# Sliding-window attention inside a two-layer trunk: half of the scaling of probabilities to GpSimd, a quarter of the PSUM copies to VectorE

**Profiler page.** The page is one execution under the profiler, slowest core; times in us unless marked ns, Lnnn a source line. Parts: engine busy times, 40 slices in busy tenths (PEclk is TensorE's granted clock), DMA queues, the critical chain, the costliest instruction groups (busy, mean ns, idle before and its releaser), DMA issues.

```text
span 1111.5 us, 16760 instructions
## 1 busy us (share of the span) xinstructions
PE 1092.0 (98%) x5658; PEld 875.8 (79%) x5658; DVE 887.6 (80%) x1245; ACT 737.4 (66%) x953; POOL 128.2 (12%) x91
## 2 busy tenths in 40 slices
PE   8999999999999999999999999999999999999997
PEld 7888888768888888888688866776888888888785
DVE  5593797378999999999866479637999999999886
ACT  6583322348878778787565469446877878787665
POOL 0000000010212212120000000002121212211000
PEclk9999999999999999999999999999999999999999
DMA  9883223337999999998851210433999999999632
GB/s 360 321 306 148 77 77 136 149 125 273 363 399 380 389 375 383 387 377 345 338 197 42 111 39 20 171 114 140 359 386 382 382 390 378 395 370 397 252 148 75
DMA packets 49732, 290.45 MB, mean 261 GB/s; under 512 B 7583, under 2 KB 7839, under 8 KB 20368
## 3 DMA queue, kind: packets, MB, share of 16 engines
q1 hardware_dynamic: 38064, 254.86, 59.3%
q0 software_dynamic: 11472, 34.64, 8.9%
q10 hardware_dynamic: 144, 0.26, 0.1%
HBM read 271.38 MB, written 26.48 MB: 268 GB/s over the span
## 4 chain that ended last, share of the span: by engine, by line
PE 91%; DVE 5%; DMA 2%; ACT 1%; issue 1%; SPq 0%; POOLq 0%; DVEq 0%; ACTq 0%
PE psum L602 86%; PE psum L941 2%; DVE arena L2693 2%; DVE arena L2706 1%; PE psum L985 1%; DMA arena<-yscr 1%; DMA yscr<-arena,cur 1%; PE psum L855 1%; PE psum L688 1%; DMA raw<-w_dense_dram 0%; DVE wlo L1963 0%; DVE h L2535 0%; DVE h L2527 0%; PE psum L1190 0%; PE psum L1323 0%
## 5 line engine op out<-in xcount | busy, mean ns | idle before, releaser
L1959 DVE TENSOR_TENSOR wlo<-raw,whi 128x2048 fp32r<-128x2048 f32 x200 | 455.8, 2289 | 50.0 <-ACT whi L1407 38.1
L602 PE MATMUL psum<-whi,ahi 128*128 128x512 f32 x1088 | 429.6, 398 | 2.7 <-ACT whi L1407 2.1
L602 PE MATMUL psum<-wlo,ahi 128*128 128x512 f32 x1088 | 421.5, 391 | 1.2 <-DVE wlo L1963 0.6
L602 PE MATMUL psum<-whi,alo 128*128 128x512 f32 x1088 | 417.4, 391 | 0.0
L1407 ACT ACTIVATE whi<-raw 128x2048 fp32r<-128x2048 f32 x200 | 382.7, 1914 | 39.9 <-PE psum L602 39.9
L602 PEld LDWEIGHTS psum<-whi,ahi 128*128 128x128 f32 x1088 | 204.4, 188 | 47.1 <-issue 4.1
L602 PEld LDWEIGHTS psum<-whi,alo 128*128 128x128 f32 x1088 | 204.7, 188 | 43.9
L602 PEld LDWEIGHTS psum<-wlo,ahi 128*128 128x128 f32 x1088 | 204.9, 189 | 41.5 <-issue 1.1
L1407 ACT ACTIVATE arena<-psum 128x512 f32<-128x512 f32 (+3 forms) x145 | 80.2, 564 | 99.7 <-PE psum L602 75.0
L1407 ACT ACTIVATE ahi<-psum 128x384 fp32r<-128x384 f32 (+2 forms) x138 | 66.8, 517 | 99.6 <-PE psum L941 39.8
L2803 POOL DMA_INDIRECT arena<-vscr,cur x32 | 68.2, 2131 | 373.8 <-DVE cur L2412 325.2
(11 more groups left out here) (228 smaller groups left out, 891.7 us busy)
## 6 DMA issues: line engine op xcount, KB each, us to landing
raw<-w_moe_dram SPq DMA_DIRECT2D x192, 1024.0 KB, 8.5
raw<-w_dense_dram SPq DMA_DIRECT2D x34, 1024.0 KB, 9.6
yscr<-arena POOLq DMA_DIRECT2D x2, 4096.0 KB, 22.3
arena<-yscr SPq DMA_DIRECT2D x6, 1024.0 KB, 7.9
vscr<-arena POOLq DMA_DIRECT2D x8, 512.0 KB, 3.2
arena<-x_dram SPq DMA_DIRECT2D x4, 512.0 KB, 12.6
h<-x_dram SPq DMA_DIRECT2D x4, 512.0 KB, 8.7
arena<-w_proj_dram POOLq DMA_DIRECT2D x2, 1024.0 KB, 7.8
```

What stands on the lines that cost most here:

```text
L602: return nc.tensor.matmul(o, l, r, start=start, stop=stop, **kw)
L1959: tt(wlo[:, b % SPL, :], raw[:, b % RAW, :], halves(whi[:, b % SPL, :]), ALU.subtract).then_inc(lo_ready, 1)
```

**Starting point.**

| what | value |
|---|---|
| time, median of 3 runs (range) | 1112.76 us (1111.39 to 1113.78) |
| profiled execution, its time and its span | 1113.44 us, 1111.5 us |
| busy over the span: TensorE, VectorE, ScalarE, GpSimd | 98%, 80%, 66%, 12% |
| chain that ended last: TensorE, VectorE | 91%, 5% |
| busy from 655.8 to 690.6 us (34.80 us): TensorE, VectorE, ScalarE, GpSimd | 33.31, 34.37, 34.75, 0.53 us |
| granted TensorE clock there | 1.00 of full speed |

**Computes.**

```python
    s = jnp.einsum('bnqkgd,bnskd->bkgnqs', q, kk).astype(jnp.float32) * scale
    ...
    s = jnp.where(mask, s, -jnp.inf)
    sink = sinks.astype(jnp.float32).reshape(C_KV_HEADS, C_GROUP)[None, :, :, None, None, None]
    m = jnp.maximum(jnp.max(s, axis=-1, keepdims=True), sink)
    e = jnp.exp(s - m)
    probs = e / (jnp.sum(e, axis=-1, keepdims=True) + jnp.exp(sink - m))
    o = jnp.einsum('bkgnqs,bnskd->bnqkgd', probs.astype(vv.dtype), vv)
    return o.reshape(bsz, t, D_MODEL) @ w_out + b_out
```

**Change tried.** In `normalise` VectorE scales heads 0 and 1 of a quad, and GpSimd, released by the reciprocal, heads 2 and 3. In quads of odd number, VectorE copies the second bank of turned probabilities in place of ScalarE, between `mask_max` of quad w+2 and `normalise` of quad w+1. TensorE's waits follow; three semaphores of the first layer are used again. GpSimd's load of the output bias stands behind its scaling of quad 14.

```diff
+        t_den, t_prob2, t_pTd = g_sig, g_silu, g_qdec
...
+        def copied(w, j):
+
+            if w % 2 and j:
+                return t_pTd, HEADS + w // 2 + 1
+            return t_pTc, w // 2 * 3 + w % 2 * 2 + j + 1
...
             def prob_T(u):
                 w, j = u // 2, u % 2
-                pe.wait_ge(t_prob, 2 * u + 2)
-                if u >= 2:
-                    pe.wait_ge(t_pTc, u - 1)
+                pe.wait_ge(*((t_prob, 2 * w + 2) if j == 0 else (t_prob2, HEADS + 2 * w + 2)))
+                if w >= 1:
+                    pe.wait_ge(*copied(w - 1, j))
...
-                pe.wait_ge(t_pTc, 2 * w + 2)
+                pe.wait_ge(*copied(w, 0))
+                pe.wait_ge(*copied(w, 1))
...
                 pT_copy(2 * w)
-                pT_copy(2 * w + 1)
+                if w % 2 == 0:
+                    pT_copy(2 * w + 1)
...
-                link(nc.vector.reciprocal(rden, ST2[:, 1, 4 * w:4 * w + 4]))
-                for k in range(4):
+                nc.vector.reciprocal(rden, ST2[:, 1, 4 * w:4 * w + 4]).then_inc(t_den, 1)
+                dve.wait_ge(t_den, HEADS + w + 1)
+                for k in range(2):
                     pr = soft(w)[:, k, first_key(w // 4):KEYS]
                     ts(pr, pr, rden[:, k:k + 1], None, ALU.mult).then_inc(t_prob, 1)
+
+            def pT_copy(w):
+
+                dve.wait_ge(t_pT, 2 * w + 3)
+                if w >= 2:
+                    dve.wait_ge(t_pv, w - 1)
+                a = first_key(w // 4)
+                nc.vector.tensor_copy(
+                    probs_T(w)[:, 1, :].rearrange("p (a b) -> p a b", a=2)[:, :, a:],
+                    PS[3][:, :].rearrange("p (a b) -> p a b", a=2)[:, :, a:]).then_inc(t_pTd, 1)
...
                     mask_max(w + 2, 1)
+                if w % 2:
+                    pT_copy(w)
                 if 1 < w < QUADS - 1:
                     normalise(w + 1)
...
-                    pool.wait_ge(t_s, QUADS)
-                    pool.dma_start(area(AR_BO, D), bout).then_inc(s_consts, 16)
+                    ST2 = area(AR_ST2, 4, 64)
+                    for w in range(QUADS):
+                        pool.wait_ge(t_den, HEADS + w + 1)
+                        for k in range(2, 4):
+                            pr = soft(w)[:, k, first_key(w // 4):KEYS]
+                            nc.gpsimd.tensor_scalar(pr, pr, ST2[:, 2, 4 * w + k:4 * w + k + 1], None,
+                                                    ALU.mult).then_inc(t_prob2, 1)
+                        if w == QUADS - 2:
+                            pool.wait_ge(t_s, QUADS)
+                            pool.dma_start(area(AR_BO, D), bout).then_inc(s_consts, 16)
```

More of the change, by code:

```diff
@@ L1360, in out1_before @@
                     if q == 1:
-                        pe.wait_ge(t_pTc, 2 * QUADS)
+                        pe.wait_ge(*copied(QUADS - 1, 0))
+                        pe.wait_ge(*copied(QUADS - 1, 1))
                     if q == 2:
```

**Forecast.** VectorE, with ScalarE as full, was taken to bound the attention: two quads from 6.50 to about 6.0 us, 2.5 us over some five pairs, counted as 2.0 after start and end costs, giving 1110.7 us, range 1108.8 to 1113.2.

**After the run.** Run time stayed within half a per cent, up by 0.22%.

The changed kernel took 1115.59 us (median of 16 runs, 1113.86 to 1116.88) against 1113.07 us before (16 runs). The ratio is 1.0022, with a 95% interval of 1.0015 to 1.0030: 2.5 us slower. The profiled execution took 1114.0 us with a span of 1112.2 us.

What follows compares the result with a forecast made beforehand.

Steps and rivals of the forecast that it cites:

- What bounds the stage: Attention, 655.8 to 690.6 us: the chain lies on VectorE, two quads take 6.50 us; ScalarE is as full, busy 34.75 of 34.80.
- The length of a scaling on GpSimd: One GpSimd scaling of 256 columns: fills suggest about 0.34 us; reading as well, guessed at 0.5 us.
- about 1.5 us were left: After the reciprocal, GpSimd's two scalings end at about 1.2 us; VectorE's copy of the turned quad stalls from about 1.5.
- the danger: GpSimd scaling of 1.2 us or more: transposes, copy, reciprocal loop exceeds 3.6 us a quad; kernel about 1117 us.
- VectorE's relief: VectorE's scaling per quad: 1.14 us becomes about 0.57; less a copy of about 0.63, net gain about 0.5 per two quads.
- The rhythm without these costs: Attention on VectorE and ScalarE: both repeat two quads in about 6.0 us, in place of 6.50.
- The saving of the whole: Whole kernel: 2.5 us over some five pairs, counted as 2.0 after copies, pipeline start and last transposes.
- ScalarE's copy: ScalarE loses one copy per two quads, 0.592 us, about 0.52 in the row of overlapped instructions.
- What is saved or lost in the attention stays: Behind the attention TensorE sets the pace, so what is saved there stays saved.

**Why the prediction was wrong.**

Forecast were 1110.7 us, some 2 us less than before, and at most 1113.2; measured were 1115.59 against 1113.07, ratio 1.0022.

**The main cause is GpSimd's scaling: it is twice as long as counted on (1.003 us for 0.5), VectorE has to wait for it in every second quad, and while it runs VectorE's own scaling is slower (0.84 us for two, 0.62 without).** With GpSimd's scaling left out, and the rest of the change kept, the kernel took 0.9983 of the time before, 1.9 us less (0.0017 x 1113; the medians, 1111.26 and 1113.72, are 2.5 apart). With GpSimd scaling scratch tiles that nobody waits for, it took 0.9998. With the real change it took 1.0022. In the stage itself, from the first masking on VectorE's chain to the first output tile, those are 34.08, 36.28 and 38.59 us: 2.20 us by GpSimd working at all, 2.31 us by the wait for it.

**What bounds the stage: right, with one engine left out.** The prediction took VectorE for the engine on the chain, 6.50 us for two quads, with ScalarE as full, and did not ask what TensorE itself needs (6.20, below). VectorE's copy added alone lengthened two quads to 7.10 us and the kernel by a ratio of 1.0030, and GpSimd's scaling alone, which relieves VectorE and not ScalarE, left the time where it was (1.0004), with ScalarE busy 34.62 of 35.00 us. There the chain lay on TensorE, which waited 0.23 us in two quads for GpSimd, so that ScalarE alone would have held the rhythm is likely and not shown.

**The length of a scaling on GpSimd: mis-sized, the step that failed first.** From two fills by GpSimd (547 ns for 512 columns, 962 for 1024) the prediction guessed 0.5 us for 256 columns. It takes 1.003 us, and 0.650 for 128 columns: 2.8 ns a column, where the fill has 0.81. The fill reads nothing, and it was no measure for this instruction. The prediction had said that about 1.5 us were left between the reciprocal and the point where VectorE's copy stalls. GpSimd's two scalings take 2.02. So the danger was named, at 1.2 us for each scaling, but the size was taken from the wrong row, and the bound itself was set too high: two scalings of 1.2 are 2.4 us, far beyond the 1.5, and VectorE already waits at 2.02.

**The wait goes round a loop.** In every odd quad w VectorE stands in a fixed order: masking of quad w+2, copy of quad w, reciprocal of quad w+1. The copy needs the transposes, these need GpSimd, and the next reciprocal stands behind the copy. In the trace of the changed kernel the loop is 2.02 us of GpSimd, 0.67 of transposes, 0.69 of copy, and two quads take 6.98 us; with GpSimd on scratch tiles, and no wait for it, 6.59. With GpSimd's scaling alone the copies stay on ScalarE, no such loop goes through VectorE, and the same 2.0 us left two quads at 6.43 and the kernel's time unchanged. So GpSimd's length alone does not explain the result: the copy on VectorE made it count. At the end of the stage the transposes ahead of the first output tile wait for GpSimd once more: 2.90 us from the last reciprocal on the chain to that tile, 2.07 before.

**VectorE's relief: mis-sized too.** The prediction counted VectorE's two scalings at 0.57 us in place of 1.14 for four. Without GpSimd's work they took 0.62. With GpSimd working beside them they took 0.84, in the changed kernel and on scratch tiles alike (455 and 460 ns for one on the mean, 352 without). So 0.30 us a quad were gained, 0.60 in two, and the copy that VectorE took over cost 0.60 to 0.69: nothing was left. With VectorE's copy alone, and all four scalings on VectorE, the stage took 38.65 us; with GpSimd's half added, 38.59. That two engines that work on different data slow each other was not in the sum at all. The Trainium skill, "SBUF — State Buffer", section "SBUF: two separate sides", says that a VectorE instruction in a two-port mode, or with two SBUF inputs, and a GpSimd instruction share a pair of ports under an exclusive lock: whichever starts first has the pair for its whole instruction, and the other blocks. The trace agrees in part. Of VectorE's two scalings the first, begun 0.06 us before GpSimd's, kept its 0.35 us; the second, begun 0.21 us after it, grew to 0.57, but it ended before GpSimd's 1.1 us were over, so it was not blocked for that whole instruction. The runs show the slowing, not what is shared, nor in which mode the scaling runs.

**The rhythm without these costs: a little too short.** Forecast were 6.0 us for two quads. With GpSimd's scaling left out VectorE repeated in 6.07, nearly as counted, but the chain lay on TensorE, 3.10 us a quad and 6.20 for two. The saving of the whole, forecast at 2.0 us, was 1.9 to 2.5 in that case; as the rhythm was set by an engine that the sum leaves out, that it comes so close is in part luck. A smaller slip changes nothing: ScalarE's copy, taken at 0.52 us overlapped, is 0.55 by the row that it goes by (13.1 us for 24 copies).

**What is saved or lost in the attention stays: right.** The stage grew by 2.58 us and the kernel by 2.5; without GpSimd's scaling the stage shrank by 1.93 and the kernel by 1.9 to 2.5.

**What to carry to other kernels.**

Before work is moved to an engine that does none of it so far, take its length from a row that reads and writes as the new instruction does, and compare it with the time to the next instruction that stands behind it in some engine's fixed order, not with that engine's busy time. Two engines working side by side on different data may each be slower than alone, as VectorE and GpSimd were here; a run in which the second works on scratch data tells that from the wait for its result. And when two engines are relieved at once, ask what the third one needs: it sets how much of the relief can be had.

**What the runs showed of the hardware that was not expected.**

GpSimd multiplies 128x256 float32 values by one scalar a partition in 1.003 us and 128x128 in 0.650 us, so 2.8 ns a column; VectorE without GpSimd's work does the same in 0.352 and 0.284 us, 0.53 ns a column. Both of GpSimd's figures are means of a longer first and a shorter second scaling: at 128x256 the first, beside VectorE's scaling, takes 1.08 to 1.11 us, the second 0.92. In the last quad of the changed kernel GpSimd starts when VectorE's scalings are over, and its first takes 0.94, as on scratch tiles (0.94): the slowing goes both ways.

VectorE's scaling from SBUF to SBUF grew from 352 to 460 ns on the mean while GpSimd worked on other data, all of it in the second of each two, and its copy of four columns from 164 to 209 ns on the mean; its masking, which reads PSUM, kept its length (481 ns without GpSimd's work, 475 with it). The Trainium skill, "GPSIMD Engine Reference", section "Engine selection", calls GpSimd's operations with one input roughly line-rate. The rows here have it at five times VectorE's time a column, and the measurement decides.
